# Two weight units of the gated delta rule multiplied whole in plain fp32 instead of split in two halves

### What is the reference?

```
qkv, z, a_g, b_g, c_q, c_kv, k_idx, w_idx, u = split_cols(h @ w_in, IN_SPLITS_2)   # qkv: 1536 columns, z: 512
qkv = silu(causal_depthwise_conv(qkv, conv_w))      # 4 taps
q, k, v = split(qkv, 3); q = l2_norm(q); k = l2_norm(k)
o = rms_norm_2(gated_delta_rule(q, k, v, g, beta), norm_g) * silu(z)
# beside it, from other columns of h @ w_in:
score = ...; _, sel = top_k(score, 64)              # 8 rounds of 8 for each half of the tokens
```

### Which lines change?

The units `("qkv", 3)` and `("qkv", 5)` join `WHOLE`: they are no longer split, and are multiplied by `pair_of_chunks` from the ring and from `hT`, the fp32 activations. The lists of split units, and what counts along them, follow from `WHOLE`.

```diff
-WHOLE = ("q0", ("mk", 2), ("mk", 3), "ug0", ("xq", 0), ("m1", 0))
+WHOLE = ("q0", ("mk", 2), ("mk", 3), "ug0", ("qkv", 3), ("qkv", 5), ("xq", 0), ("m1", 0))
...
             for i in range(1, 6):
-                split_pair(("qkv", i), "mix2")
+                if ("qkv", i) in WHOLE:
+                    pair_of_chunks(("qkv", i), ("qkv", i))
+                else:
+                    split_pair(("qkv", i), "mix2")
             split_pair(("z", 0), "mix2")
```

### What did one profiled run look like?

One profiled execution on the slowest core, in us unless ns is written; L12 is line 12 of the kernel. 1 busy time (PEld: TensorE's weight loads), 2 busy tenths in 40 slices (PEclk: granted clock), 3 DMA queues, 4 the chain that ended last, 5 costly groups with the idle time before them and its releaser, 6 DMA issues.

```text
span 960.0 us, 13518 instructions
## 1 busy us (share of the span) xinstructions
PE 877.3 (91%) x5610; PEld 774.2 (81%) x5610; DVE 577.4 (60%) x831; ACT 408.6 (43%) x555; POOL 137.1 (14%) x176
## 2 busy tenths in 40 slices
PE   6987998998999999999859978879988889999998
PEld 5985976897899999999548777578767679999996
DVE  4349673536468777766618997666263657555552
ACT  4367233444336544443324553523143445444440
POOL 0150000210100000000207895053000000000000
PEclk9996998998999999999979899899998999999999
DMA  8964344353256565564043423002023138665541
GB/s 286 298 193 140 129 156 152 111 192 115 88 197 217 181 209 185 175 200 152 0 135 119 144 88 132 1 1 89 1 88 124 52 129 267 190 199 182 175 132 44
DMA packets 92344, 136.01 MB, mean 142 GB/s; under 512 B 4435, under 2 KB 76763, under 8 KB 92028
## 3 DMA queue, kind: packets, MB, share of 16 engines
q1 hardware_dynamic: 90428, 129.90, 41.4%
q10 hardware_dynamic: 1120, 2.62, 0.8%
q0 software_dynamic: 736, 2.63, 0.8%
HBM read 133.56 MB, written 1.06 MB: 140 GB/s over the span
## 4 chain that ended last, share of the span: by engine, by line
PE 76%; DVE 14%; ACT 4%; issue 3%; POOL 2%; DMA 2%; SPq 0%; POOLq 0%; DVEq 0%; ACTq 0%
PE work L2042 32%; PE acc L2042 25%; PE work L2497 3%; PE work L1998 3%; DVE split_extra_slot L1379 1%; DVE split_operands L1379 1%; PE work L2019 1%; DMA weight_ring<-in_w_in 1%; DVE arena L1658 1%; ACT hT L906 1%; PE work L2316 1%; PE work L1987 1%; PE work L2296 1%; PE work L2194 1%; PE work L2004 1%
## 5 line engine op out<-in xcount | busy, mean ns | idle before, releaser
L2042 PE MATMUL work<-split_operands 128*128 128x256 f32 x1824 | 223.9, 283 | 4.0 <-DVE split_operands L1379 4.0
L2042 PEld LDWEIGHTS work<-split_operands 128*128 128x128 f32 x1824 | 221.7, 192 | 6.1 <-issue 5.0
L1379 DVE TENSOR_TENSOR split_operands<-weight_ring,split_operands 128x2048 fp32r<-128x2048 f32 x73 | 167.8, 2302 | 94.3 <-ACT split_operands L926 93.8
L2042 PE MATMUL acc<-split_operands 128*128 128x512 f32 x840 | 197.6, 391 | 3.5 <-DVE split_operands L1541 2.5
L2042 PEld LDWEIGHTS acc<-split_operands 128*128 128x128 f32 x840 | 155.9, 188 | 36.4 <-DVE split_operands L1541 2.9
L926 ACT ACTIVATE split_operands<-weight_ring 128x2048 fp32r<-128x2048 f32 x73 | 139.1, 1910 | 103.4 <-PE acc L2042 45.9
L2042 PE MATMUL work<-split_operands,split_extra_slot 128*128 128x256 f32 x1056 | 137.7, 292 | 17.3 <-DVE split_extra_slot L1379 14.7
L2042 PEld LDWEIGHTS work<-split_operands,split_extra_slot 128*128 128x128 f32 x1056 | 135.1, 200 | 19.9 <-issue 16.3
L1379 DVE TENSOR_TENSOR split_extra_slot<-weight_ring,split_extra_slot 128x2048 fp32r<-128x2048 f32 x34 | 78.5, 2310 | 50.8 <-ACT split_extra_slot L926 50.5
L913 ACT ACTIVATE arena<-work 128x512 f32<-128x512 f32 (+1 forms) x68 | 37.6, 559 | 147.0 <-PE work L2042 86.7
L926 ACT ACTIVATE split_extra_slot<-weight_ring 128x2048 fp32r<-128x2048 f32 x34 | 64.9, 1909 | 57.4 <-DMA weight_ring<-in_w_in 19.9
(11 more groups left out here) (310 smaller groups left out, 937.8 us busy)
## 6 DMA issues: line engine op xcount, KB each, us to landing
weight_ring<-in_mlp_w SPq DMA_DIRECT2D x32, 1024.0 KB, 5.5
weight_ring<-in_w_up SPq DMA_DIRECT2D x22, 1024.0 KB, 5.1
weight_ring<-in_w_in SPq DMA_DIRECT2D x20, 1024.0 KB, 6.5
weight_ring<-in_w_down SPq DMA_DIRECT2D x11, 1024.0 KB, 4.8
weight_ring<-in_w_out SPq DMA_DIRECT2D x8, 1024.0 KB, 4.8
weight_ring<-in_w_mk SPq DMA_DIRECT2D x4, 1024.0 KB, 6.2
weight_ring<-in_w_mv SPq DMA_DIRECT2D x4, 1024.0 KB, 5.4
weight_ring<-in_w_mq SPq DMA_DIRECT2D x4, 1024.0 KB, 4.9
```

Of the source, the lines that this page charges most:

```text
L1379: dve.tensor_tensor(slot[:, 1, :], weights(split_units[i], 2048), slot[:, 0, :], ALU.subtract).then_inc(low_ready, 1)
L2042: ins = pe.matmul(out, lhs(p), rhs(q), start=(start and n == 0), stop=(stop and n == 2))
```

### How long did it take before?

| what | us |
|---|---|
| median of 3 runs (lowest, highest) | 961.83 (961.36, 965.58) |
| the profiled execution, its span in the trace | 961.84, 960.0 |
| TensorE matmul busy | 877.3 (91%) |
| VectorE busy | 577.4 (60%) |
| ScalarE busy | 408.6 (43%) |
| one high half on ScalarE (line 926), mean | 1.91 |
| one low half on VectorE (line 1379), mean | 2.30 |
| issue of the loads of z 0 and the first unit of the output projection | 557.03, 575.20 |

### Faster or slower?

The edit cost 0.52% of the run time.

The changed kernel takes 967.51 us (median of 14 runs, 961.77 to 970.30) against 962.46 us for the kernel before (median of 14 runs): ratio 1.0052, 95% interval 1.0038 to 1.0066. It is slower by about 5 us. The profiled execution took 965.98 us, its span 964.2 us, 4.2 us more than before.

A forecast was written before the change was run, and what follows sets the result against it. VectorE paces the product from about 550 to 600 us. The first z unit's late load moves the last taps from 592.6 to 596.8 us and the following chain by 2.5 to 3 us: 964.7 us, range 961.0 to 968.0.

The forecast's parts named there:

- The direction and the path: Slower, through the fourth unit's late-freed slot, the first z unit's load, the third unit's taps and the second z product.
- the taps of the third unit: On VectorE, held behind the first z unit's low half: start moves from 566.03 to 575.3 us, VectorE idle meanwhile.
- the end of the fourth product: On TensorE, 557.15 + 7.5 = 564.6 us; only then can the first z unit's load start, issued at 557.0 before.
- the end of the last taps: On VectorE, 575.3 + 21.5 = 596.8 us against 592.6; it took 26.6 us before, including splits now gone or done.
- slack for the longer plain products: TensorE idles before three units, so it can take plain products of 7.5 us each against 5.98 us split.
- the delay of this stage: Square roots, softmax and delta rule hang on the second z product and move by 2.5 to 3 us.
- The forecast's own sum for the second z product: Its bank frees some 4.5 us before the last taps end at 596.8; start put at 592.5 to 593, before 590.20.
- The term that was too small: Lower TensorE clock in the second z product after some 7 us idle: no size in the 964.7 us forecast.
- a less likely case: Second z product at lower clock and VectorE's tail slipping: about 967.5 us; strongest way to clearly slower, given 0.25.
- The other half of that case: VectorE's tail slips as well as the lower TensorE clock, together about 967.5 us; no separate size given.

### Why was the prediction right, and which term was too small?

The forecast was 964.7 us, 2.9 us above the time it started from, within 961 to 968; the measured time is 967.51, 5.05 us above its reference. The direction and the path are those that the forecast gave. It held a change within 0.5% for likelier than a slower kernel, 0.67 against 0.25; the ratio is 1.0052, just beyond that line.

**The main cause.** A whole unit gives its ring slot back only when its product is done. The load of the first z unit, which takes the slot of the fourth unit, started at 565.1 us instead of 557.0. The lookahead that counts split units made ScalarE and VectorE ask for this z unit before the taps of the third unit. ScalarE waited 14.0 us for the load, VectorE 8.7 us for ScalarE, more than the two low halves (2.30 us each) it no longer makes. The second z product waited 6.56 us for the taps of the fifth unit. With only the order of the requests changed, and both units still whole, VectorE's wait fell from 8.70 to 1.96 us, this product moved from 592.80 to 586.47 us and the time fell from 967.51 to 962.27 us.

**What the forecast had right.** It put the end of the fourth product at 564.6 us (traced: 565.1), the taps of the third unit at 575.3 (575.46), the end of the last taps at 596.8 (597.2) and the second z product at 592.5 to 593 (592.80). It said that TensorE has slack for the longer plain products. That holds: with the sixth unit alone made whole, whose slot no early load waits for, the kernel took 959.67 us, 0.34% less than before. And it said that the delay of this stage goes through to the end: 3.33 us of plain delay at this place in the kernel before raised its time by 2.8 us.

**Where luck helped.** That these times agree so well is in part two errors that cancel. The trace of the changed kernel was 0.92 us late before the stage began, which is within the spread from trace to trace (542.70 to 544.93 over eight traces); and the plain product of the fourth unit took 6.92 us, not the 7.5 that the forecast took as the average of four. The forecast's own sum for the second z product, 596.8 less 4.5, gives 592.3 us and a shift of 2.1, not 2.5 to 3. Counted from the start of the stage, the shift was 1.68 us.

**The term that was too small.** The forecast moved the chain by 2.5 to 3 us, the shift of the start of the second z product, and left a lower clock in that product to a less likely case, for which it named about 967.5 us. It was the traced case. After 6.56 us of idling the granted clock was 0.50 from 590 to 595 us, the lower of its two levels (1.2 of 2.4 GHz), and the product took 7.57 us instead of 5.99. With matmuls put into the wait, it took 6.02 us. This term, put at nothing in the sum, measured 1.58 us; with the shift of 1.68 us the stage lost 3.26. The other half of that case, that VectorE's tail would slip as well, did not happen: from the start of the third unit's taps to the end of the last taps VectorE took 21.7 us, and the forecast had 21.5. That the median still came out at 967.51 us is luck: what fills the gap is the open part below.

The Trainium skill, "TensorE: Matmul & The Clock Gate", section "Part 1: The HAM clock gate", says that the clock has two levels, 1.2 and 2.4 GHz, and that activity releases the throttle; the trace agrees, with 0.50 after the wait and 1.00 from 560 to 575 us where TensorE was not idle.

**What 3.26 us leave open.** The medians differ by 5.05 us, 1.79 more. The 14 runs of the changed kernel fall into two groups by their mean granted clock: six at 0.963 (median 966.7 us), seven at 0.954 to 0.956 (967.75 to 970.30, median 969.7), and one at 0.968 (961.77). Of 31 runs of the kernel before, 28 were at 0.963 or above. The runs at the lower clock took 3.0 us longer. Against the group at 0.963 alone the kernel before is 4.24 us faster, so the lower group makes up 0.8 of the missing 1.8 us, and no run here explains the other 1.0. The profiled execution is one of those at 0.963, so the place of the lower group's loss is not seen. With matmuls put into TensorE's wait, the kernel took 965.74 us, and none of ten runs was below 0.963: 1.8 us less than the median of the changed kernel, but 1.0 less than its group at 0.963. That fits a clock lost in or after this wait, but it isn't shown why half of the runs lose it.

A loss of clock behind the stage is seen in the traces of four other kernels, between 600 and 760 us. With both units whole and the first z unit asked for one step later, the stage was 4.6 us shorter than before, and everything behind it 4.8 us longer, with a granted clock of 0.83 against 0.94 from 700 to 760 us. With the fourth unit alone whole, what lies behind was 4.3 us longer, and 2.9 us when the first z unit was also asked for one step earlier; with matmuls put into the wait of the changed kernel it was 1.5 us. In all four, four matmuls that follow a wait of 3.08 us soon behind the stage took 2.04 or 2.05 us, where the kernel before and the changed kernel took 1.10 after the same wait. What decides it from program to program stays open; no run here takes it apart.

### What carries over to other kernels?

When a resource is released by a later event than before (here a ring slot by the product rather than by the split), follow the next load into that slot, and then every in-order queue that will ask for what it brings: with both units whole the late load cost VectorE 8.7 us where its request came too early, and 1.96 us where it came one step later. A request can also come too late: with the fourth unit alone whole, VectorE came to the z unit's low half only at 578.84 us, TensorE ran dry for 4.84 us, and the kernel took 965.94 us; with the request one step earlier it took 962.15. A lookahead that counts along a list changes its meaning when entries leave the list. Look also at what the new wait does to TensorE's clock, and compare what lies behind the changed stage by its length, since a gain in the stage can be lost there.

### What was not expected of the hardware?

A plain fp32 product of a unit was cheaper than its average over the page of the kernel before told: it took 7.07 us at full clock, not 7.5, and 6.92 on the chain. The profile's figure of 30.0 us for four such products holds one at 8.69 us, run partly at a lower clock (0.81 from 725 to 734 us). The Trainium skill, "FP8 and Floating Point Precision", section "TensorE Precision Notes", says that true fp32 takes four passes. With 16 matmuls that is 64 passes; from the start of the plain product to that of the next one (558.02 to 564.74 us) this makes 6.72/64 = 105 ns each, as an estimate by that page. A split product's 48 matmuls started 5.76/48 = 120 ns apart (552.26 to 558.02 us). The trace shows 32 matmuls for the 16 of the program, and cannot tell how many passes lie in each.

The changed kernel, one program on one core, spread over 8.5 us from run to run (961.77 to 970.30), with mean granted clocks between 0.954 and 0.968. The Trainium skill, "TensorE: Matmul & The Clock Gate", section "Part 1: The HAM clock gate", says that the number of matmuls that run at the lower clock varies between runs of one kernel; the runs here show it only as a mean clock that varies.
